# A two-layer diffusion trunk on one core: modulation weights in units of 2048 columns, four 32-column products side by side, x loaded first

## The chip, the cores and the metric

The kernel runs on one core of a Trainium2 chip. The metric is the device time of one execution in microseconds (us). Beside the plain runs there is one profiled execution, from which all rows below come.

## What is computed

A trunk of two layers over 512 tokens of width 1024, with 256 context tokens as a prefix. Cut to what matters here:

```python
for i in range(DEPTH):                       # 2
    m = silu(c) @ ada_w[i] + ada_b[i]        # 1024 x 6144; c is one row
    sh1, sc1, g1, sh2, sc2, g2 = split(m, 6)
    a = rmsnorm(h, norm_mix_w[i]) * (1 + sc1) + sh1
    if i == 0:                               # the context has a row of its own, c_ctx
        mc = silu(c_ctx) @ ada_w[i] + ada_b[i]
        ac = rmsnorm(ctx, norm_mix_w[i]) * (1 + csc1) + csh1
        y = even_mixer(a, ac, ...)           # gated 31-tap convolution beside 8-head latent attention
    else:
        y = short_conv_mixer(a, ...)
    h = h + g1 * y
    f = rmsnorm(h, norm_ffn_w[i]) * (1 + sc2) + sh2
    h = h + g2 * moe_ffn(f, ...)             # 64 experts, top 6, one shared expert
return rmsnorm(h, final_norm_w)
```

Everything is fp32. `ada_w` is 2 x 1024 x 6144, some 50 MB.

## The kernel before

Each engine has its own program, and semaphores tie them together. SP (SyncE) issues the large loads in order, POOL (GpSimd) the small loads and the stores. Nothing reorders the work within a queue: an instruction that waits holds back all behind it.

**Modulation.** The 12288 columns of `ada_w` are taken in 24 chunks of 512, eight products each: the stationary operand `csil[:, :, k]` has two columns (the rows c and c_ctx), the moving one is `adaw[:, m % 2, k, :]`, 128 x 512 (`ada_part`, line 624). The sums land on PSUM partitions 0 and 1. VectorE adds the bias chunk to them (`ada_row_of`, line 1215) into `mrow`, POOL stores the chunk in the DRAM tensor `modulation` (`store_rows`, line 484), and rows or columns of it are loaded again when they are used: `acol` (shift and scale by column, line 493), `g1b`, `a2b`, `b2b`, `g2b` (rows spread over the partitions, line 496). `adaw` has two slots of 2 MB; SP's `load_ada` (lines 334 and 335) loads a chunk and its bias as soon as the row of the chunk two before is done.

**Where the chunks stand.** Chunks 0 to 3 (shift and scale of the first norm) come first in TensorE's program, then the transposes of the convolution weights, then the transposes of the normed rows `rn` (line 652, for each of eight k one part of x and one of the context, in two PSUM banks by turns). ScalarE copies each transpose out with scale and shift applied (`aT`, line 985), so that it waits for `acol`. SP's order there is c, c_ctx, chunks 0 and 1, x (`h`), context (`hc`), chunks 2 and 3, the latent weights. ScalarE squares the rows of x and context once both are there (line 973), VectorE makes `rn` (line 1232).

Then TensorE projects to the latent (line 664), to the rotary key (line 670) and to the gated convolution input (line 680, four pairs), computes chunks 4 to 7 into banks 4 and 5, transposes the latents (lines 693 to 700) and makes the values (line 709).

**Attention** is a loop of 32 steps, 8 heads of 4 query tiles. In step n TensorE makes at t = 2 the next head's keys (line 720, banks 6 and 7, 64 partitions) and queries (line 725, bank 5), then the scores of step n + 1 (line 738), a quarter of a chunk (line 624), waits for the exponential of step n, transposes the probabilities (line 766, banks 6 and 7), computes another quarter of the chunk, waits for ScalarE's copy of the transposes (`pT`, line 1035), and multiplies with the values (PV, line 773). At t = 2 both quarters stand behind the transposes. A chunk takes two steps, so chunks 8 to 23 fill the loop. VectorE per step: the row maximum of the next scores (line 1289), four taps of the convolution (line 1272), the reciprocal, the scaled output (line 1306), and every second step a modulation row; at t = 2 also the rotary half of the next head's queries (lines 1283 to 1285, 32 partitions). POOL stores each chunk; after chunk 11 it loads layer 0's rows.

Behind the loop come the mean and variance of the convolution, the output projection (line 799, weights in the two slots of `adaw`), the residual on VectorE, which first scales `a2b` (line 1338), and the experts, and then layer 1 in the same manner.

Of the kernel before, what the change touches and what calls it, by code (L numbers as in the profile page):

```python
# [6 lines left out]
P = 128  # L7
# [26 lines left out]
UNIT = KC // 2 * 2 * DE  # L34


def build(nc, a, out, scratch):
# [7 lines left out]
    with stack:  # L45
# [4 lines left out]

        h = keep("h", [P, TT, D])
# [9 lines left out]
        csil = keep("csil", [P, 2, KC])  # L61
        acol = keep("acol", [P, 2, 2, KC])
        nwcol = keep("nwcol", [P, DEPTH, KC])
        g1b = keep("g1b", [P, D])
# [3 lines left out]
        def region():  # L68

            return ExitStack()  # L70


# [26 lines left out]
        mrow = keep("mrow", [2, 2, HB])  # L99
        adab = keep("adab", [2, 2, HB])  # L100
# [27 lines left out]
        hc = m0e("hc", [P, TC, D])  # L128
        r0e.close()
# [101 lines left out]
        c_in = sem("c_in"); x_in = sem("x_in"); hc_in = sem("hc_in"); const_in = sem("const_in"); rows_in = sem("rows_in")  # L231
        q_const = sem("q_const"); pool_set = sem("pool_set")
        ada_in = both("ada_in"); ada_ps = sem("ada_ps"); ada_row = sem("ada_row")
# [10 lines left out]
        u_ps = sem("u_ps"); sg_out = sem("sg_out"); v_out = sem("v_out")  # L244
# [75 lines left out]
        CHUNKS = 2 * NSEC  # L320
        FIRST = 4
        MID = 4
# [3 lines left out]
        def _(sp):  # L326
            sp.dma_start(ccol[:, 0, :], c.rearrange("a (p k) -> (a p) k", k=KC)).then_inc(c_in, 16)
            sp.dma_start(ccol[:, 1, :], c_ctx.rearrange("(p k) -> p k", k=KC)).then_inc(c_in, 16)
            def load_ada(m):

                l, n = m // CHUNKS, m % CHUNKS
# [3 lines left out]
                sp.dma_start(adab[:, m % 2, :], a["ada_b"][l:l + 1, n * HB:(n + 1) * HB].partition_broadcast(2).rearrange("p a d -> p (a d)")).then_inc(ada_in[m % 2], 16)  # L335

            for m in range(2):
                load_ada(m)
            sp.dma_start(h[:, :, :], x[0].rearrange("(t p) d -> p t d", p=P)).then_inc(x_in, 16)
            sp.dma_start(hc[:, :, :], ctx_in[0].rearrange("(t p) d -> p t d", p=P)).then_inc(hc_in, 16)  # L340
            for m in range(2, FIRST):
                load_ada(m)
            sp.dma_start(wlat[:, :, 0:LAT], win_d[:, :, 2 * CONV:]).then_inc(wlat_in, 16)
            sp.wait_ge(acol_in, 32)
            for ci in range(CC):
# [4 lines left out]
                if ci == 1:  # L350
                    sp.dma_start(wuq[:, :, :, 0:NOPE + ROPE], a["ev_w_uq"][0].rearrange("(p j) h d -> p j h d", j=2)).then_inc(wu_in, 16)
                    sp.dma_start(wukv[:, :, :], a["ev_w_ukv"][0]).then_inc(wu_in, 16)
                    load_ada(FIRST)
                    load_ada(FIRST + 1)
            for m in range(FIRST + 2, DEPTH * CHUNKS):
                load_ada(m)
            wo0v = wo0.rearrange("p b k n -> p (b k n)").rearrange("p (c n) -> p c n", n=D)
            sp.wait_ge(ada_row, DEPTH * CHUNKS - 1)
            sp.dma_start(wo0v[:, 0:CC, :], a["ev_w_out"][0, CONV:, :].rearrange("(p c) n -> p c n", c=CC)).then_inc(woa_in, 16)
            sp.wait_ge(ada_row, DEPTH * CHUNKS)  # L360
# [14 lines left out]
            def experts(l):  # L375
# [3 lines left out]
                for b in range(2):  # L379
                    sp.wait_ge(mod_st[b], 16 * CHUNKS * DEPTH // 2)  # L380
# [82 lines left out]
        def _(pool):  # L463
            for dst, name in ((ident, "k_ident"), (before, "k_before"), (rope, "k_rope")):
                pool.dma_start(dst[:, :], a[name]).then_inc(const_in, 16)
            pool.dma_start(crow[0:TAPS, :], a["ev_conv_w"][0].rearrange("t a n -> t (a n)")).then_inc(rows_in, 16)
            for j, name in enumerate(("ev_conv_b", "ev_ln_w", "ev_ln_b")):
                pool.dma_start(crow[TAPS + j:TAPS + j + 1, :], a[name]).then_inc(rows_in, 16)
            pool.dma_start(orow[:, :], a["od_conv_w"][0].rearrange("t a n -> t (a n)")).then_inc(rows_in, 16)
            pool.dma_start(qnw[:, :], a["ev_q_norm_w"].rearrange("a (p j) -> p (a j)", j=2)).then_inc(q_const, 16)  # L470
            pool.dma_start(kvw[:, :], a["ev_kv_norm_w"].rearrange("a p -> p a")).then_inc(q_const, 16)
            pool.dma_start(nwcol[:, :, :], a["norm_mix_w"].rearrange("l (p k) -> p l k", k=KC)).then_inc(q_const, 16)
            nc.gpsimd.memset(ones[:, :], 1.0).then_inc(pool_set, 1)
# [6 lines left out]
            def store_rows(m0, m1):  # L480
                for m in range(m0, m1):
                    pool.wait_ge(ada_row, m + 1)
                    n = m % CHUNKS
                    pool.dma_start(M_dram[m // CHUNKS][:, n * HB:(n + 1) * HB], mrow[:, m % 2, :]).then_inc(mod_st[m % 2], 16)

            def rows_stored(m):

                for b in range(2):
                    pool.wait_ge(mod_st[b], 16 * m // 2)
# [12 lines left out]

            store_rows(0, FIRST)
            rows_stored(FIRST)
# [20 lines left out]
            pool.wait_ge(pool_set, 7)  # L525
# [5 lines left out]
            store_rows(FIRST, CHUNKS)  # L531
            rows_stored(CHUNKS)
# [3 lines left out]
            store_rows(CHUNKS, DEPTH * CHUNKS)  # L536
            rows_stored(DEPTH * CHUNKS)
            pool.wait_ge(t_out, 2 * KC)
# [71 lines left out]
        def _(pe):  # L610
# [8 lines left out]
            def ada_part(m, k0, k1, o):  # L619

                if k0 == 0:
                    pe.wait_ge(ada_in[m % 2], 32 * (m // 2 + 1))
                for k in range(k0, k1):
                    ins = mmul(o[0:2, :], csil[:, :, k], adaw[:, m % 2, k, :], start=(k == 0), stop=(k == KC - 1))  # L624
                if k1 == KC:
                    ins.then_inc(ada_ps, 1)

            pe.wait_ge(csil_ok, 1)
            for m in range(FIRST):
# [989 lines left out]
```

## Time and profile before

| | us |
|---|---|
| median of 3 runs | 2314.91 |
| lowest and highest | 2313.16, 2316.81 |
| the profiled execution | 2318.33 |
| its span, first to last instruction | 2316.2 |
| TensorE busy | 2072.9 (89%) |
| VectorE busy | 1648.6 (71%) |
| ScalarE busy | 1295.1 (56%) |
| GpSimd busy | 501.6 (22%) |

PE is TensorE's matmul, PEld its weight loads, DVE VectorE, ACT ScalarE, SPq and POOLq the queues of SP and POOL. A row of the timeline is a run of like instructions: start, duration, engine, line, operation, what is written and read, count, and in brackets how long the engine sat idle before it and what ended that. An fp32 product shows as two matmul records. Matmul ends are modelled and may reach into the next record; the distance between starts is the better measure.

### The profile page before, as it was taken

What the parts mean: (1) busy time and instruction counts of PE and PEld (TensorE: products, weight loads), DVE (VectorE), ACT (ScalarE), POOL (GpSimd) and SP (SyncE); (2) the same over time, 40 slices, a digit from 0 to 9 for tenths busy, and PEclk for the clock granted to TensorE, in tenths of its full rate; (3) what the DMA queues carried; (4) which work ended last, traced back from release to release, by engine and by line L of the source; (5) the groups of instructions that cost most, each with busy time, mean ns of one, the idle gap of its engine ahead of it and who ended that gap; (6) DMA issues with size and microseconds to landing.
All of it is one profiled execution on the core that took longest, in us unless ns stands there. A gap on an engine that the chain in (4) does not pass through costs nothing.

```text
span 2316.2 us, 31785 instructions
## 1 busy us (share of the span) xinstructions
PE 2072.9 (89%) x8950; PEld 1499.4 (65%) x8950; DVE 1648.6 (71%) x2180; ACT 1295.1 (56%) x1914; POOL 501.6 (22%) x608
## 2 busy tenths in 40 slices
PE   6998999997889999999999089988899999999970
PEld 1532444444778888888887068647688888888860
DVE  1002666634689999999997743346799999999968
ACT  1202222223078888888887132121688888888861
POOL 2000000002023333333332300002133333333313
PEclk8899999998899999999999589988899999999985
DMA  6314344322289999999998823021899999999955
GB/s 246 125 37 146 134 167 144 112 73 105 84 311 377 383 381 384 370 373 374 364 375 315 303 67 106 1 96 35 305 369 363 378 393 396 384 379 378 369 199 227
DMA packets 204400, 586.54 MB, mean 253 GB/s; under 512 B 41117, under 2 KB 74989, under 8 KB 185280
## 3 DMA queue, kind: packets, MB, share of 16 engines
q1 hardware_dynamic: 164176, 529.62, 61.7%
q0 software_dynamic: 40176, 56.30, 6.7%
q8 instruction: 28, 0.46, 0.1%
q14 instruction: 20, 0.16, 0.0%
HBM read 597.20 MB, written 74.55 MB: 290 GB/s over the span
## 4 chain that ended last, share of the span: by engine, by line
PE 86%; DVE 9%; ACT 2%; DMA 2%; issue 1%; SPq 0%; POOL 0%; DVEq 0%; ACTq 0%; POOLq 0%
PE pp L615 18%; PE pp L617 18%; PE pp L616 18%; PE pp L624 7%; PE pp L914 5%; PE pp L799 5%; DVE acc L1535 4%; PE pp L680 2%; PE pp L773 2%; PE pp L738 2%; PE pp L858 1%; PE pp L664 1%; DMA adab<-in_ada_b 1%; PE pp L766 1%; PE pp L899 1%
## 5 line engine op out<-in xcount | busy, mean ns | idle before, releaser
L1367 DVE TENSOR_TENSOR wl<-adaw,wh 128x1024 fp32r<-128x1024 f32 x520 | 613.5, 1220 | 42.5 <-ACT wh L1071 41.9
L1071 ACT ACTIVATE wh<-adaw 128x1024 fp32r<-128x1024 f32 x532 | 540.5, 1084 | 12.9 <-PE pp L617 12.9
L615 PE MATMUL pp<-wh,xTh 128*128 128x512 f32 x1040 | 420.2, 404 | 8.2 <-DVE wl L1367 8.2
L617 PE MATMUL pp<-wh,xTl 128*128 128x512 f32 x1040 | 409.7, 394 | 0.0
L616 PE MATMUL pp<-wl,xTh 128*128 128x512 f32 x1040 | 407.9, 392 | 0.0
L1367 DVE TENSOR_TENSOR wl<-raw,wh 128x1024 fp32r<-128x1024 f32 x260 | 307.1, 1222 | 39.1 <-ACT wh L1071 38.9
L579 POOL DMA_INDIRECT rows_of_experts<-yo,yid x130 | 137.3, 1056 | 717.4 <-ACT yo L1123 690.1
L1071 ACT ACTIVATE wh<-raw 128x1024 fp32r<-128x1024 f32 x260 | 263.4, 1079 | 0.0
L615 PE MATMUL pp<-wh,hTh 128*128 128x512 f32 x552 | 231.4, 419 | 18.9 <-DVE hTl L1380 10.0
L615 PEld LDWEIGHTS pp<-wh,xTh 128*128 128x128 f32 x1040 | 198.4, 191 | 45.5 <-issue 4.3
L617 PEld LDWEIGHTS pp<-wh,xTl 128*128 128x128 f32 x1040 | 196.9, 189 | 43.2
L616 PEld LDWEIGHTS pp<-wl,xTh 128*128 128x128 f32 x1040 | 197.5, 190 | 37.4
L617 PE MATMUL pp<-wh,hTl 128*128 128x512 f32 x552 | 221.1, 401 | 0.0
L1115 ACT ACTIVATE xTh<-pp 128x512 fp32r<-128x512 f32 x260 | 141.4, 596 | 141.9 <-PE pp L914 141.9
L616 PE MATMUL pp<-wl,hTh 128*128 128x512 f32 x552 | 219.6, 398 | 0.0
L624 PE MATMUL pp<-adaw,csil 128*2 128x512 f32 x384 | 181.4, 612 | 18.2 <-DMA adab<-in_ada_b 18.2
L568 POOL DMA_INDIRECT xg<-rows_for_experts,xid x130 | 150.2, 1156 | 117.1 <-POOL xid L564 107.5
L1496 DVE TENSOR_TENSOR xTl<-pp,xTh 128x512 fp32r<-128x512 f32 x260 | 165.9, 677 | 2.1 <-ACT xTh L1115 2.1
L914 PEld LDWEIGHTS pp<-ident,xg 128*128 128x128 f32 x1040 | 136.4, 192 | 11.0 <-DMA xg<-rows_for_experts,xid 0.4
L914 PE MATMUL pp<-ident,xg 128*128 128x128 f32 x1040 | 136.9, 275 | 0.0
L615 PEld LDWEIGHTS pp<-wh,hTh 128*128 128x128 f32 x552 | 106.5, 193 | 39.4 <-issue 10.5
L617 PEld LDWEIGHTS pp<-wh,hTl 128*128 128x128 f32 x552 | 105.7, 192 | 23.6
(274 smaller groups left out, 2759.1 us busy)
## 6 DMA issues: line engine op xcount, KB each, us to landing
adaw<-in_exp_w_gate SPq DMA_DIRECT2D x195, 512.0 KB, 5.4
adaw<-in_exp_w_up SPq DMA_DIRECT2D x195, 512.0 KB, 6.9
adaw<-in_exp_w_down SPq DMA_DIRECT2D x65, 1024.0 KB, 7.5
raw<-in_exp_w_down SPq DMA_DIRECT2D x65, 1024.0 KB, 7.4
adaw<-in_ada_w SPq DMA_DIRECT2D x24, 2048.0 KB
raw<-in_exp_w_gate SPq DMA_DIRECT2D x65, 512.0 KB, 4.8
raw<-in_exp_w_up SPq DMA_DIRECT2D x65, 512.0 KB, 6.8
yl<-rows_of_experts SPq DMA_DIRECT2D x16, 1536.0 KB, 9.4
```

Of the source, the lines that this page charges most:

```text
L568: nc.gpsimd.indirect_dma_start(xg[:, b, :], None, F_dram[l][:, :], bass.IndirectOffsetOnAxis(ap=xid[:, b:b + 1], axis=0), bounds_check=N - ...
L579: nc.gpsimd.indirect_dma_start(Y_dram[l][:, :], bass.IndirectOffsetOnAxis(ap=yid[:, b:b + 1], axis=0), yo[:, b, :], None, bounds_check=N * ...
L615: mmul(o, lh, rh, start=start, stop=False)
L616: mmul(o, lh, rl, start=False, stop=False)
L617: return mmul(o, ll, rh, start=False, stop=stop)
L624: ins = mmul(o[0:2, :], csil[:, :, k], adaw[:, m % 2, k, :], start=(k == 0), stop=(k == KC - 1))
L799: ins = mmul(bank(base + n % 2), left(k, t), wv[:, k, half * HB:(half + 1) * HB], start=(k == 0), stop=(k == KC - 1))
L914: ins = nc.tensor.transpose(bank(g)[:, k * P:(k + 1) * P], xg[:, b, kk:D:KC], ident[:, :])
L1071: nc.scalar.activation(wh[:, u, cols], raw(r)[:, cols], ACT.Copy).then_inc(s["whd" if u == 2 else "whg"], 1)
L1115: nc.scalar.activation(xTh[:, b, g * KC // 2:(g + 1) * KC // 2, :].rearrange("p k n -> p (k n)"), bank(g), ACT.Copy).then_inc(s["x_hi"], 1)
L1367: ins = V.tensor_tensor(wl[:, u, cols], raw(r)[:, cols], wh[:, u, cols].bitcast(f32), ALU.subtract)
L1496: V.tensor_tensor(xTl[:, b, part, :].rearrange("p k n -> p (k n)"), bank(g), xTh[:, b, part, :].rearrange("p k n -> p (k n)").bitcast(f32) ...
```

## The change

Modulation is taken in 6 groups of 2048 columns, each in 4 units of two k; a unit is 2 MB as a chunk was, with rows of 8 KB. For each k four products run into partitions 0 to 31, 32 to 63, 64 to 95 and 96 to 127 of bank 5, one for each 512 columns of the group. Their stationary operand is padded to 32 columns by zeros. One row addition over 128 partitions ends a group, and four stores take its rows to DRAM. The bias is loaded once, ahead, into all groups' places (`adab`, in the space of g1b, a2b and others), so layer 0's rows are loaded after the last group.

The order ahead of the first layer changes: SP loads x, unit 0, the context, units 1 to 3 (2 and 3 into space of later weights), the latent weights. The transposes of `rn` go through four banks and are copied out unscaled; units 1 to 3 stand between and behind them; then VectorE (tokens) and ScalarE (context) apply scale and shift to `aT` in place. Units 4 to 7 stand where chunks 4 to 7 stood. In attention the part of a unit ahead of the wait for the exponential is gone, and half a unit stands behind the transposes of every step. The two parts of a head's keys go to partitions 0 to 63 and 64 to 127 of bank 6, and the queries to bank 7.

```diff
+SUPER = 4 * HB
+SUPERS = 6 * D // SUPER
+ADA_UNITS = KC // 2
-        csil = keep("csil", [P, 2, KC])
+        csil = keep("csil", [P, KC, 32])
-        mrow = keep("mrow", [2, 2, HB])
-        adab = keep("adab", [2, 2, HB])
+        mrow = keep("mrow", [P, 2, HB])
+        adab = ra.enter_context(nc.sbuf_tensor("adab", [P, SUPERS * DEPTH, HB], f32))
...
             def load_ada(m):
-                if m >= 2:
-                    sp.wait_ge(ada_row, m - 1)
-                sp.dma_start(adaw[:, m % 2, :, :], adaw_d[l][:, :, n * HB:(n + 1) * HB]).then_inc(ada_in[m % 2], 16)
-                sp.dma_start(adab[:, m % 2, :], ...)
-            for m in range(2):
-                load_ada(m)
+                if m >= 4:
+                    sp.wait_ge(ada_used, 4 * (m - 3 if m < 6 else m - 1))
+                sp.dma_start(ada_slots[:, m % 2, :, :], ada_source(m)).then_inc(ada_in[m % 2], 16)
             sp.dma_start(h[:, :, :], ...)
+            load_ada(0)
             sp.dma_start(hc[:, :, :], ...)
-            for m in range(2, FIRST):
-                load_ada(m)
+            load_ada(1)
+            sp.dma_start(ada_wab, ada_source(2)).then_inc(ada_in[2], 16)
+            sp.dma_start(ada_wuq, ada_source(3)[:, 0, :]).then_inc(ada_in[3], 16)
+            sp.dma_start(adax[:, :], ada_source(3)[:, 1, :]).then_inc(ada_in[3], 16)
...
# POOL
+            nc.gpsimd.memset(csil[:, :, :], 0.0).then_inc(pool_set, 1)
...
+            nc.gpsimd.memset(adab[:, :, :], 0.0).then_inc(pool_set, 1)
+            for j in range(4):
+                pool.dma_start(adab[32 * j:32 * j + 2, :, :], ada_bias[j:j + 1, :, :]...).then_inc(q_const, 16)
-            store_rows(0, FIRST)
+            store_rows(0)
...
-            store_rows(FIRST, CHUNKS)
+            for s in range(1, DEPTH * SUPERS):
+                store_rows(s)
             load_row(0, G1, g1b, g1_in)
             load_ffn_rows(0)
             load_row(0, G2, g2b, g2_in)
-            store_rows(CHUNKS, DEPTH * CHUNKS)
...
# TensorE
-            def ada_part(m, k0, k1, o):
-                for k in range(k0, k1):
-                    ins = mmul(o[0:2, :], csil[:, :, k], adaw[:, m % 2, k, :], start=(k == 0), stop=(k == KC - 1))
+            def ada_half(m, kk):
+                s, k = m // ADA_UNITS, 2 * (m % ADA_UNITS) + kk
+                if kk == 0:
+                    pe.wait_ge(*ada_arrived(m))
+                if k == 0 and s:
+                    pe.wait_ge(ada_row, s)
+                for j in range(4):
+                    ins = mmul(bank(5)[32 * j:32 * (j + 1), :], csil[:, k, :], ada_weights(m, kk)[:, j * HB:(j + 1) * HB], start=(k == 0), stop=(k == KC - 1))
+                    if kk:
+                        ins.then_inc(ada_used, 1)
-            for m in range(FIRST):
-                ada_part(m, 0, KC, bank(m % 2))
-            pe.wait_ge(ada_row, FIRST)
+            ada_half(0, 0)
+            ada_half(0, 1)
...
-                        ins = nc.tensor.transpose(bank(n % 2)[:, t * P:(t + 1) * P], rn[...], ident[:, :])
+                        ins = nc.tensor.transpose(bank(n % 4)[:, t * P:(t + 1) * P], rn[...], ident[:, :])
+                if k % 4 == 3:
+                    m = k // 4 + 1
+                    ada_half(m, 0)
+                    ada_half(m, 1)
+            ada_half(3, 0)
+            ada_half(3, 1)
-            pe.wait_ge(t_out, 2 * KC)
+            pe.wait_ge(rn_done, TT + TC + KC)
+            pe.wait_ge(t_out, 3 * KC)
...
-            for m in range(FIRST, FIRST + MID):
-                ada_part(m, 0, KC, bank(4 + m % 2))
+            for m in range(ADA_UNITS, MID):
+                ada_half(m, 0)
+                ada_half(m, 1)
...
-                for n0, nn in ((0, HB), (HB, KEYS - HB)):
-                    ins = mmul(pp[3][0:NOPE, n0:n0 + nn], wukv[:, hd, 0:NOPE], ckvT[:, n0:n0 + nn], start=True, stop=True)
+                for row0, n0, nn in ((0, 0, HB), (NOPE, HB, KEYS - HB)):
+                    mmul(bank(6)[row0:row0 + NOPE, 0:nn], wukv[:, hd, 0:NOPE], ckvT[:, n0:n0 + nn], start=True, stop=True).then_inc(kn_ps, 1)
...
-                if early:
-                    ada_part(m, k0, k0 + early, bank(5))
                 pe.wait_ge(ex, n + 1)
...
-                ada_part(m, k0 + early, k0 + KC // 2, bank(5))
+                ada_half(MID + n // 2, n % 2)
...
# ScalarE
-                    nc.scalar.activation(o, bank(n % 2)[:, 0:width], ACT.Identity, scale=acol[...], bias=acol[...]).then_inc(t_out, 1)
+                    nc.scalar.activation(o, bank(n % 4)[:, 0:width], ACT.Copy).then_inc(t_out, 1)
+            act.wait_ge(acol_in, 32)
+            act.wait_ge(ada_col, 1)
+            act.wait_ge(t_out, 2 * KC)
+            for k in range(KC):
+                nc.scalar.activation(aT[:, k, 0:NCTX], aT[:, k, 0:NCTX], ACT.Identity, scale=acol[...], bias=acol[...]).then_inc(t_out, 1)
...
# VectorE
-            def ada_row_of(m, src):
-                V.tensor_tensor(mrow[:, m % 2, :], src[0:2, :], adab[:, m % 2, :], ALU.add).then_inc(ada_row, 1)
+            def ada_row_of(s):
+                V.tensor_tensor(mrow[:, s % 2, :], bank(5), adab[:, s, :], ALU.add).then_inc(ada_row, 1)
...
+            ada_row_of(0)
+            column_gains(0)
+            for k in range(KC):
+                V.tensor_scalar(aT[:, k, NCTX:], aT[:, k, NCTX:], acol[:, 1, 0, k:k + 1], acol[:, 0, 0, k:k + 1], ALU.mult, ALU.add).then_inc(rn_done, 1)
...
-                if n % 2:
-                    ada_row_of(FIRST + MID + n // 2, bank(5))
                 dve.wait_ge(pv_ps, n + 1)
                 V.tensor_scalar(oo[...], bank(4)[:, 0:VH], ...).then_inc(o_out, 1)
+                if n % 8 == 7:
+                    ada_row_of(2 + n // 8)
```

## Rows read from the trace of the kernel before

**Rows 1.** The page: the chain by line, and the group of line 624.

```profile
PE pp L615 18%; PE pp L617 18%; PE pp L616 18%; PE pp L624 7%; PE pp L914 5%; PE pp L799 5%; DVE acc L1535 4%; PE pp L680 2%; PE pp L773 2%; PE pp L738 2%; PE pp L858 1%; PE pp L664 1%; DMA adab<-in_ada_b 1%; PE pp L766 1%; PE pp L899 1%
...
L624 PE MATMUL pp<-adaw,csil 128*2 128x512 f32 x384 | 181.4, 612 | 18.2 <-DMA adab<-in_ada_b 18.2
```

**Rows 2.** The chain in order of time in attention: start us, us, what.

```profile
249.83 1.48 PE pp L773 x12
251.31 1.35 PE pp L738 x4
252.66 1.81 PE pp L624 x4
254.47 0.81 PE pp L766 x6
255.28 1.81 PE pp L624 x4
...
265.82 1.43 PE pp L720 x4
267.25 1.93 PE pp L725 x4
...
269.21 0.69 DVE rt L1283
...
271.48 0.84 PE pp L766 x6
272.33 3.53 PE pp L624 x8
```

**Rows 3.** The timeline of an ordinary attention step, VectorE and ScalarE.

```profile
252.70 0.96 DVE L1289 TENSOR_REDUCE stat<-pp 128x1 f32<-128x768 f32 x1 [1.06 <-PE pp L738]
...
253.57 3.11 DVE L1272 SCALAR_TENSOR_TENSOR cy<-vpad,cvw,cy 128x512 f32<-128x512 f32 x4
...
255.31 0.81 ACT L1035 ACTIVATE pT<-pp 128x768 f32<-128x768 f32 x1 [5.56 <-PE pp L766]
...
258.68 0.28 DVE L1306 TENSOR_SCALAR oo<-pp,stat 128x64 f32<-128x64 f32 x1 [1.80 <-PE pp L773]
```

**Rows 4.** The timeline ahead of the first projection.

```profile
26.01 1.06 ACT L973 ACTIVATE rn<-h 128x1024 f32<-128x1024 f32 x1 [22.70 <-DMA hc<-in_ctx]
...
32.00 16.79 PE L624 MATMUL pp<-adaw,csil 128*2 128x512 f32 x32 [3.04 <-DMA adab<-in_ada_b]
...
36.56 1.41 DVE L1232 TENSOR_SCALAR rn<-hc,rstd 128x1024 f32<-128x1024 f32 x2
...
48.82 0.68 DVE L1215 TENSOR_TENSOR mrow<-pp,adab 2x512 f32<-2x512 f32 x1 [6.19 <-PE pp L624]
...
55.17 1.24 ACT L985 ACTIVATE aT<-pp,acol 128x512 f32<-128x512 f32 x2 [21.30 <-DVE acol L1221]
...
56.00 1.55 PE L652 MATMUL pp<-ident,rn 128*128 128x128 f32 x6 [4.56 <-ACT aT L985]
...
70.37 26.95 PE L664 MATMUL pp<-wlat,aT 128*128 128x384 f32 x96 [0.90 <-ACT aT L985]
```

**Rows 5.** The timeline between the gated projections and attention.

```profile
167.81 13.90 PE L624 MATMUL pp<-adaw,csil 128*2 128x512 f32 x32
...
175.58 0.54 SPq L334 DMA_DIRECT2D adaw<-in_ada_w  x1
...
184.03 15.59 PE L624 MATMUL pp<-adaw,csil 128*2 128x512 f32 x32 [2.32 <-DMA adab<-in_ada_b]
```

**Rows 6.** Busy time by stretch; the last three: granted clock, DMA share, GB/s.

```profile
20.00:25.00 5.00, 5.00 (x13) 1.00 (x12) 0.68 (x1) 0.00 (x0) 0.55 (x1) 1.00 0.93 360
```

**Rows 7.** The timeline behind the attention loop, POOL and VectorE.

```profile
477.96 0.51 POOL L484 DMA_DIRECT2D modulation<-mrow  x1 [12.42 <-DVE mrow L1215]
...
483.94 1.46 POOL L493 DMA_DIRECT2D acol<-modulation  x2 [5.47 <-issue]
...
496.59 1.22 DVE L1338 SCALAR_TENSOR_TENSOR a2b<-a2b,nrow 128x1024 f32<-128x1024 f32 x1
```

More of the change, by code:

```diff
@@ L128, in build @@
         hc = m0e("hc", [P, TC, D])
+        adax = m0e("adax", [P, SUPER])
         r0e.close()
@@ L228, in build @@
         bank = lambda i: pp[i // 2][:, (i % 2) * HB:(i % 2 + 1) * HB]
[L231 removed]
+        c_in = sem("c_in"); x_in = sem("x_in"); hc_in = sem("hc_in"); const_in = sem("const_in")
         q_const = sem("q_const"); pool_set = sem("pool_set")
[L233 removed]
+        ada_in = [sem(f"ada_in_{b}") for b in range(4)]; ada_used = sem("ada_used"); ada_row = sem("ada_row")
         mod_st = both("mod_st"); acol_in = sem("acol_in"); ada_col = sem("ada_col"); g1_in = sem("g1_in"); ab_in = sem("ab_in"); g2_in = sem("g2_in")
@@ L478, in _, with store_rows @@
             nc.gpsimd.iota(pair_val[:, :, :], pattern=[[8 * P, TT], [1, 8]], base=-EMPTY, channel_multiplier=8, allow_small_or_imprecise_dtypes=True).then_inc(pool_set, 1)
[L480 to L489, printed above, removed]
+            def store_rows(s):
+                pool.wait_ge(ada_row, s + 1)
+                for j in range(4):
+                    col = s % SUPERS * SUPER + j * HB
+                    pool.dma_start(M_dram[s // SUPERS][:, col:col + HB], mrow[32 * j:32 * j + 2, s % 2, :]).then_inc(mod_st[s % 2], 16)
             def load_columns(l):
@@ L529, in _ @@
                 nc.gpsimd.tensor_copy(kT[NOPE:NOPE + ROPE, b, :], krT[NOPE:NOPE + ROPE, :]).then_inc(kr_copy, 1)
-            store_rows(FIRST, CHUNKS)
-            rows_stored(CHUNKS)
+            for s in range(1, DEPTH * SUPERS):
+                store_rows(s)
+            for b in range(2):
+                pool.wait_ge(mod_st[b], 64 * DEPTH * SUPERS // 2)
             load_row(0, G1, g1b, g1_in)
@@ L750, in _ @@
                     scores(n + 1)
-                m, k0 = FIRST + MID + n // 2, n % 2 * KC // 2
-                early = KC // 4 if t != 2 else 0
-                if n % 2 == 0 and early:
-                    pe.wait_ge(ada_row, m)
-                if early:
-                    ada_part(m, k0, k0 + early, bank(5))
                 pe.wait_ge(ex, n + 1)
@@ L1222, in column_gains @@
                 ins.then_inc(ada_col, 1)
-            for m in range(2):
-                ada_row_of(m, bank(m % 2))
             dve.wait_ge(sq_done, TT + TC)
@@ L1232, in _ @@
                 V.tensor_scalar(rn[:, t, :], h[:, t, :] if t < TT else hc[:, t - TT, :], rstd[:, t:t + 1], None, ALU.mult).then_inc(rn_done, 1)
-            for m in range(2, FIRST):
-                ada_row_of(m, bank(m % 2))
-            column_gains(0)
             dve.wait_ge(cw_ps, 1)
@@ L1261, in _ @@
                 V.tensor_tensor(vpad[:, ci, PAD:PAD + N], bank(6), csg[:, ci % 2, :], ALU.mult).then_inc(v_out, 1)
-            for m in range(FIRST, FIRST + MID):
-                ada_row_of(m, bank(4 + m % 2))
+            ada_row_of(1)
             def conv_steps():
```

144 lines of the change are left out of this document (75 added, 69 removed).

## The prediction

> **What bounds the kernel now.** I read three views, in this order. First the page's chain by line and its costliest groups: TensorE carries most of the chain, its largest shares are the expert matmuls (lines 615 to 617), which the change leaves alone, and 7% are the modulation products of line 624 [rows 1]. There are 192 such products and 384 records, so each fp32 product is two records, one after the other. They stand in three places: ahead of the first layer, between the gated projections and attention, and inside attention.
>
> Second, the chain in order of time through attention. An ordinary step is TensorE end to end: PV 1.48, scores 1.35, four records 1.81, transposes 0.81, four records 1.81, together 7.26 us [rows 2]. Half of every step is line 624. A step that also makes the next head's keys and queries goes 1.43, 1.93, a stretch until the transposes at 271.48 in which VectorE makes the rotary half of the query, 0.84, eight records 3.53, and 1.48: from 265.82 to 277.34, 11.5 us [rows 2]. There are 32 steps, 7 with a head. Third, the timeline around that chain: in an ordinary step VectorE works 0.96 + 3.11 + 0.28 and a short reciprocal, some 4.55 us, and ScalarE's copy of the transposed probabilities takes 0.81 [rows 3]. Both lie beside TensorE today, with slack.
>
> Ahead of the first layer the chain is: two chunks, a load, two more chunks (32 records in 16.8 us from 32.00), row addition at 48.82, a store and reload, modulated copies from 55.17, first projection at 70.37 [rows 4]. The normed rows were done at 37.97 and waited.
>
> **The change, part by part.** *Products.* Their number (192) and columns (512 each) stay. New is that four stand in different 32-column strips of the array. No row shows two strips at work at once, so their cost is bounded from both sides. Above: as today, eight records at 0.44 us, 3.53 [rows 2]. Below: all four at once, two record times, 0.9; less is excluded, as each product still streams its own 512 columns twice. I take a value between, from order: the two records of a product use the same strip and follow one another, and the program gives A A B B C C D D. If TensorE starts records in program order, as in every row read, B's first starts only when A's second does: A's second runs beside B's first, and so on. Eight records then take five record times, 2.15 us, and a unit of sixteen takes nine, 3.9, when another half follows at once.
>
> *Attention.* The early quarter ahead of the wait for the exponential goes, and the whole half stands behind the transposes, where TensorE must wait for ScalarE's copy anyway (0.81 and its signals, 0.9). A step becomes 1.35 + 0.85 + 2.15 + 1.48 and some 0.1 of gaps, 5.95: 1.3 less, 25 times, 32.5 us. VectorE's 4.55 still fits. In a head step the key projection's two parts go into the two halves of the columns: between 0.86 (overlapped) and 1.43 (as now); I take 0.9 in the same spirit. Then 0.9 + 1.93 + 2.25 (query) + 0.85 + 2.15 + 1.48 = 9.6, 1.9 less, 7 times, 13. ScalarE's key copy in two pieces costs some 0.2 more beside the query's 2.1: nothing. Sum -46. A unit's slot is free from its second half until three steps on, 3 x 5.95 - 2.15 = 15.7 us; a 2 MB load takes 8.4 (issued 175.58, used 184.03 [rows 5]): no wait.
>
> *Between projections and attention.* Today two chunks, 2.32 of waiting, two chunks: 167.81 to 199.62, 31.8 us [rows 5]. After: units 4 and 5 are there, 3.9 + 3.7. Unit 6's load starts when 4 is read (3.9), lands 8.4 later at 12.3; unit 7's follows in the queue, 2.1 MB at 360 GB/s [rows 6] is 5.8, so about 18; with 3.9 for it and 1 to 2 of slower records after an idle stretch, about 23. Gain 9. What is late next is the load: even free products would leave about 18. The stretch waits in TensorE's queue ahead of the latent transposes, which nothing else can pass.
>
> *Ahead of the first layer.* SP's queue now has x, one unit, the context, then three units and the latent weights. The context, last to land ahead of the norms, has one 2.1 MB transfer less in front of it: 26.0 - 5.8 = 20.2. From it to the last normed row it was 12.0 (26.01 to 37.97 [rows 4]): 32.2. Raw transposes of four k at 1.55 (slow clock, as now [rows 4]; 0.81 in attention): 38.4. Unit 1: 3.9 and up to 3 for slow records (16.8 for 32 [rows 4] against 13.90 [rows 5]): 44.8. Four more k at the copies' pace: 50.5. Units 2 and 3: 17 record times, 7.4: 57.9. The units land some 5.8 apart behind the context, at 26, 32 and 38, each ahead of its use. From row addition to the modulated copies it took 6.35 (48.82 to 55.17); four stores instead of one add three issues of 0.51 [rows 7]; and the modulation is now a pass of its own, eight VectorE operations of half of 0.70, 2.9, with ScalarE's context half beside it: 10.9 together. The first projection starts near 68.8 instead of 70.4: gain 2, between a gain of 8 and a loss of 8. POOL's longer start (a bias fill and four bias loads) is hidden, as its next work is the store near 58. The gated weights wait for the reloaded columns as before; they are needed 37 us after that.
>
> *The end of attention.* Gate and shift rows of both layers are now loaded only after the last of the six rows: POOL's queue then holds four stores, five row loads and the column load. The last single store was issued at 477.96 and seen landed at 483.94, beside a weight load [rows 7]. I count from 478.4, the end of that issue and of the loop. Four stores from +1.2, landed by about +7.5, loads issued by +10, landed by +16 (the store's 6); VectorE asks for them at 496.59, +18.2 [rows 7]. Covered by some 2 us, and by as much again as the first product follows later; uncovered it costs what it is late, at most some 4.
>
> Of counted increments the Trainium skill (TensorE: Matmul & The Clock Gate, Part 3, the per-tile semaphore tail) says that they serialize, about 26 ns each; four on every second half would by its fit give an estimate of 0.08 us more than one, under 2 us over 24 units. No row here shows it, and by it the time would be some 2 us later.
>
> **Sum.** -46 - 9 - 2 = -57. The profiled execution took 2318.3 (span 2316.2 and 2.1 around it), 3.4 above the median 2314.9. So 2261 for such an execution, 2258 for the median. A measurement of this kernel tells about 0.2%, 4.6 us, from no change.
>
> **Rivals.** *Full overlap*: the four strips take each its own pair, with no order between strips. For it: nothing ties strips together but the order of records. Against: no row shows one record pass another. A half then takes 0.9, hidden under ScalarE's copy; an ordinary step is 4.65, just above VectorE's 4.55, which becomes the second bound; 25 x 2.6 + 7 x 3.15 = 87. Between projections and attention the loads leave 18: 14. The front gains 8. Together -109: 2206. The Trainium skill states this way out (same page, Part 3, the span model): tiles cost one matmul and about 4 ns for each further one; no row here has such tiles.
>
> *No overlap, and slower*: the strips share what limits a record (the stream of 4-byte columns), so a half stays 3.53. Its place is the front: 38.4 + 9.9 + 5.7 + 13.9 + 10.9 = 78.8, 8.4 later than today, as the separate modulation pass and three more stores are then paid with nothing against them. Attention keeps 7.26; the middle gains 2.5 (units 4 and 5 load ahead). Sum +6: 2321. It decides once a half takes over about 3.4. For it: the records' length is the same for 2 as for 128 output columns (four in 1.81 and 1.93 [rows 2]), so it is the stream that costs; against: each strip could be fed on its own. This is also the case that the change does not do what its words say.
>
> *Partial overlap*, a half of 2.7 or so: attention gains about 25, the sum 30: 2285.
>
> **How the numbers follow.** Staggered pairs 0.46, full overlap 0.27, none 0.19, partial 0.08. The likeliest gives 2258; its own range is 2245 to 2276 (front between -8 and +5, middle -11 to -5, attention -52 to -38). The range reaches down to full overlap with its bound and up over the staggered case: 2195 to 2282, leaving out none and part of partial. None lies at 2321 with some 5 us either way: 0.12 slower, 0.06 the same. Faster 0.82.
>
> **What would show it.** In attention the distance from one scores group to the next: 5.95 right, 4.65 full overlap, 7.3 none; eight records of a half spanning 2.15, 0.9 or 3.5. Between projections and attention a wait of 4 to 6 us for a weight load that stands there in every case but none. First projection near 69. The row loads landed ahead of VectorE's scale of them. Wrong if steps are bound by VectorE, or if the front is later than today with overlapped strips.

## The result, and the profile after

| | before | after |
|---|---|---|
| median of 4 runs each, us | 2314.03 (2312.28 to 2316.81) | 2196.71 (2194.14 to 2198.09) |
| the profiled execution, its span | 2318.33, 2316.2 | 2198.09, 2196.3 |
| TensorE, VectorE, ScalarE busy | 2072.9, 1648.6, 1295.1 | 1930.8, 1637.3, 1296.7 |

The ratio is 0.9491, with a 95% interval of 0.9477 to 0.9505: 117 us less. The forecast of 2258 had half of that. The time is inside the range only because the range was drawn down to the rival of full overlap: it is what that rival gave, 2206, less 9 us.

The chain by line on the page of the changed kernel. The modulation products (now line 652) hold 2% of the chain, where line 624 held 7% [rows 1].

```profile
PE pp L640 19%; PE pp L642 19%; PE pp L641 19%; PE pp L932 5%; PE pp L817 5%; DVE acc L1557 4%; PE pp L711 3%; PE pp L791 2%; PE pp L652 2%; PE pp L764 1%; PE pp L876 1%; PE pp L695 1%; PE pp L784 1%; PE pp L917 1%; DMA hc<-in_ctx 1%
```

The chain in order of time through two ordinary attention steps and one that makes a head (start, duration, what), to be laid beside [rows 2]:

```profile
211.69 1.34 PE pp L764 x4
213.03 0.66 PE pp L784 x6
213.69 0.99 PE pp L652 x8
214.69 1.48 PE pp L791 x12
216.17 1.34 PE pp L764 x4
...
219.17 1.48 PE pp L791 x12
220.65 1.00 PE pp L749 x3
221.65 1.93 PE pp L751 x4
...
225.88 0.84 PE pp L784 x6
226.72 1.00 PE pp L652 x8
227.72 1.48 PE pp L791 x12
```

From one scores group (line 764) to the next it is 4.48 us, where it was 7.26. The half unit, eight records, takes 0.99; before, the two quarters took 3.6. A head step takes 8.55 from PV to PV (219.17 to 227.72), where it took 11.5.

The timeline of one such step, with what runs beside the half unit:

```profile
209.14 0.16 PEld L652 LDWEIGHTS pp<-adaw,csil 128*32 128x32 f32 x8 [0.17 <-issue]
209.14 1.07 PE L652 MATMUL pp<-adaw,csil 128*32 128x512 f32 x8
209.25 0.81 ACT L1058 ACTIVATE pT<-pp 128x768 f32<-128x768 f32 x1 [2.79 <-PE pp L784]
209.47 3.10 DVE L1294 SCALAR_TENSOR_TENSOR cy<-vpad,cvw,cy 128x512 f32<-128x512 f32 x4
```

All eight weight loads are busy for 0.16 us together, and the half ends about when ScalarE's copy ends (209.25 + 0.81). Record by record, the trace has the first four records, one from each product, 6 to 7 ns apart from 209.140 on, and the four second ones as close together 0.454 us later. VectorE's parts (0.96, 3.10, a reciprocal of 0.16, 0.28) make 4.50, as before [rows 3]: it has almost no idle time left.

The chain ahead of the first projection, beside [rows 4]:

```profile
33.32 5.38 PE pp L676 x24
38.71 2.15 PE pp L652 x16
40.86 3.03 PE pp L676 x24
43.88 3.69 PE pp L652 x32
...
47.68 0.70 DVE mrow L1238
...
55.23 3.75 DVE aT L1262 x8
...
59.42 15.65 PE pp L695 x42
```

The first projection starts at 59.42 in place of 70.37. The context is there some 5 us sooner, the row addition at 47.68 in place of 48.82, and the transposes already lie behind.

The timeline between the gated projections and attention, TensorE and SP's queue, beside [rows 5]:

```profile
156.22 3.64 PE L652 MATMUL pp<-adaw,csil 128*32 128x512 f32 x32
165.61 3.58 PE L652 MATMUL pp<-adaw,csil 128*32 128x512 f32 x16 [5.75 <-DMA adaw<-in_ada_w]
170.58 1.93 PE L652 MATMUL pp<-adaw,csil 128*32 128x512 f32 x16 [1.39 <-DMA adaw<-in_ada_w]
172.44 1.22 PE L723 MATMUL pp<-ident,cqs 128*128 128x128 f32 x8
...
158.28 14.73 SPq L357 DMA_DIRECT2D adaw<-in_ada_w  x4
```

16.2 us in place of 31.7, and 7.1 of them are waits for loads.

The timeline behind the attention loop, POOL and VectorE, beside [rows 7]:

```profile
361.54 1.98 POOL L513 DMA_DIRECT2D modulation<-mrow  x4 [35.92 <-DVE mrow L1238]
...
378.46 1.22 DVE L1360 SCALAR_TENSOR_TENSOR a2b<-a2b,nrow 128x1024 f32<-128x1024 f32 x1
```

VectorE's scale at 378.46 has no idle time in front of it: the late row loads cost nothing.

By stage, as distances of starts in the chains of the two profiled executions:

| stage | before | after | change | forecast |
|---|---|---|---|---|
| start to first projection | 70.37 | 59.42 | -10.95 | -2 |
| projections to the middle units | 97.5 | 96.9 | -0.6 | 0 |
| middle units | 31.7 | 16.2 | -15.5 | -9 |
| from there to the first scores | 15.3 | 14.7 | -0.5 | 0 |
| attention loop | 263.5 | 173.0 | -90.5 | -46 |
| loop to the second part of the output projection | 20.15 | 20.15 | 0 | 0 |
| the rest | | | -1.8 | 0 |

### The profile page after: what moved, and what is told of

The parts are those of the page before. It is cut to its first block, busy times and chain, and to the rows that moved or that the text cites. A ratio compares the mean times of both kernels' runs of the same rounds, so it can differ in the third digit from the quotient of the medians.

```text
span 2196.3 us, 31763 instructions
## 1 busy us (share of the span) xinstructions
PE 1930.8 (88%) x8950; PEld 1478.0 (67%) x8950; DVE 1637.3 (75%) x2170; ACT 1296.7 (59%) x1930; POOL 502.0 (23%) x614
## 4 chain that ended last, share of the span: by engine, by line
PE 84%; DVE 10%; ACT 2%; DMA 2%; issue 1%; POOL 0%; SPq 0%; DVEq 0%; ACTq 0%; POOLq 0%
PE pp L640 19%; PE pp L642 19%; PE pp L641 19%; PE pp L932 5%; PE pp L817 5%; DVE acc L1557 4%; PE pp L711 3%; PE pp L791 2%; PE pp L652 2%; PE pp L764 1%; PE pp L876 1%; PE pp L695 1%; PE pp L784 1%; PE pp L917 1%; DMA hc<-in_ctx 1%
## 5 line engine op out<-in xcount | busy, mean ns | idle before, releaser
L641 PEld LDWEIGHTS pp<-wl,hTh 128*128 128x128 f32 x552 | 106.6, 193 | 17.8
```

Source lines behind the costliest of these rows:

```text
L641: mmul(o, lh, rl, start=False, stop=False)
```

## The experiments

The theory after the result: the four column strips run side by side at no cost, each with its own two records, and everything else follows from the half of 0.99 us. Line numbers are each kernel's own. "Before" had a median of 2314.46 beside the first four runs, 2315.11 beside the next four, 2318.28 beside the three after them, 2313.97 beside the last.

**Everything in one strip.** The products from the second k of each group on all add into partitions 0 to 31, so the group's sums are mixed; number, shapes and order of the products are the same.

```diff
+row0 = 32 * j if k == 0 else 0
-ins = mmul(bank(5)[32 * j:32 * (j + 1), :], csil[:, k, :], ...)
+ins = mmul(bank(5)[row0:row0 + 32, :], csil[:, k, :], ...)
```

> The changed kernel, but from the second k of each group on all four products go to the first strip (the sums of the four are mixed there; the other strips keep the first k's product). Number, size, order and loads of the products stay. Theory (the gain is the overlap of the strips): a half takes 8 records one after the other, 3.4 to 3.5 us instead of 0.99, in 28 of the 32 attention steps: +2.5 each, +71; the middle computes 4 units serially instead of waiting for loads, +10; the front +10 to +15: 2285 to 2300 in all. Rival (the gain is the new order of loads and waits, not the strips): under 2215, a half stays near 1 us.

Measured: 2271.34 (one execution). The chain in order of time, an ordinary step:

```profile
240.27 0.66 PE pp L785 x6
240.93 3.55 PE pp L653 x8
244.48 1.48 PE pp L792 x12
```

A half of eight records takes 3.55 and an ordinary step 7.04 (238.93 to 245.96); the first half of a group, still in four strips, takes 1.02. The first projection starts at 73.93, 14.5 later than in the changed kernel, and the output projection at 469.2 in place of 371.1: 98 later, inside the 88 to 103 that the theory expected for the whole. The whole is only 75 longer, below that, as the mixed modulation routes other tokens: the experts behind it have 1024 and 544 records in each of their groups in place of 1040 and 552, and from that point to the end the kernel takes 25 us less. So the time of the whole is not to be read here, the stages are. They give the overlap 98 us.

**Strip by strip.** In the eight units ahead of attention, the program gives both products of strip 0, then both of strip 1, and so on.

```diff
-for j in range(4):          # for each k
+for j in range(4):
+    for kk in range(2):
```

> The changed kernel, but in the 8 units ahead of attention the program goes through both k of one strip before the next strip (A1 A2 B1 B2 C1 C2 D1 D2, each two records) instead of k by k. Attention is unchanged. Theory (each strip takes its own records in turn, whatever stands between them in the program): a unit stays 4 record times, 1.7 to 1.9 us, first records of all four strips within 0.1 us of each other; the whole time stays within 2 us. Rival (records start in program order, the prediction's step): a strip's first record starts only when the last of the strip before has started, 13 record times, 5.6 us for a unit, some 3.7 more for each of the units that no load hides: +10 to +15 us in all.

Measured: 2194.69 (one execution). The timeline of TensorE, a unit ahead of the first projection and the two between projections and attention:

```profile
43.95 1.94 PE L665 MATMUL pp<-wab,csil 128*32 128x512 f32 x16
...
156.27 3.68 PE L665 MATMUL pp<-adaw,csil 128*32 128x512 f32 x32
```

Nothing changed: 1.94 for a unit, where one strip after the other in program order would take some 5.6. Record by record, the sixteen of the unit at 43.95 start in four sets of four, 13 ns apart within a set, at 43.946, 44.399, 44.828 and 45.258, and only the last set carries the count that the program puts on the second product of each strip. So the last strip's first product, seventh of the eight in the program, starts 0.04 us after the first strip's, ahead of the first strip's own second record at 44.399. The order of the program does not tie the strips together, and "staggered pairs" falls. The Trainium skill (TensorE: Matmul & The Clock Gate, Part 3) says that matmuls keep program order in start and end; for these records the trace differs, and the measurement decides.

**One strip alone in attention.** Of the units in attention only the last of the four products is left, so three quarters of groups 2 to 5 are not computed.

```diff
+if m >= MID and j < 3:
+    continue
```

> The changed kernel, but in attention only the fourth strip's product is computed (three quarters of the modulation of groups 2 to 5 are left out); loads, waits and row additions stay. Theory (four strips cost what one costs): a half goes from 0.99 to 0.9 or so, and as the copy of the probabilities takes as long, the step stays 4.4 to 4.48: 2190 to 2197 in all, ratio to the kernel before 0.947 to 0.949. Rival (the four strips share some of the stream, so that four cost more than one): a step falls to 4.2 or less: 2188 or less.

Measured: 2197.81 (2196.19 to 2198.88), ratio 0.9496 [0.948, 0.9512], 0.8 above the expected range and 1.1 above the kernel with all four, less than the spread of either. The chain in order of time:

```profile
211.35 0.98 PE pp L654 x2
212.33 1.48 PE pp L793 x12
```

Two records take 0.98, eight in four strips 0.99; three quarters of the modulation work in attention cost nothing that can be seen. As ScalarE's copy covers some 0.9 of a half, this row alone would not show a few tenths; the units ahead of attention, with no copy beside them, do: the sixteen records of the run before start within 1.35 us (43.946 to 45.298), in four sets some 0.43 apart, as four records of one strip would. The Trainium skill (same page and part, the span model) puts such tiles at one matmul's time and about 4 ns for each further tile. In kind the trace agrees: in the changed kernel records of different strips start 6 to 7 ns apart. Of the tail of counted increments, an estimate of 0.08 us in the prediction, nothing is seen on TensorE's path: in the changed kernel, behind the four counted records of unit 2, which start from 45.126 us on, unit 3 starts at 45.556, the 0.43 that lies between any two sets.

**The half ahead of the wait for the exponential**, so that it no longer lies beside ScalarE's copy.

```diff
+ada_half(MID + n // 2, n % 2)
 pe.wait_ge(ex, n + 1)
...
-ada_half(MID + n // 2, n % 2)
```

> The changed kernel, but the half unit of each attention step stands ahead of the wait for the exponential instead of behind the transposes. Theory (behind the transposes it is hidden under ScalarE's copy of 0.81): ordinary steps go from 4.48 to 5.3 to 5.4, 25 of them, +20 to +23; in the 7 head steps it falls into the wait for VectorE's query and costs under 0.3: 2216 to 2220 in all, ratio 0.957 to 0.960. Rival (the step is bound by VectorE's 4.5 us of work and the place on TensorE does not matter): 2196 to 2200.

Measured: 2226.12 (2222.72 to 2227.68), ratio 0.9612 [0.9596, 0.9628]. The chain in order of time, one step:

```profile
214.92 1.55 PE pp L791 x12
...
217.82 0.99 PE pp L652 x8
218.81 0.82 PE pp L785 x6
...
219.66 0.82 ACT pT L1058
```

The copy now stands in the chain. The step is 5.60 (214.92 to 220.52), 1.12 more, above the 5.3 to 5.4 expected: 0.88 for the copy and its signals, 0.16 for transposes that must end before the copy starts (0.82 in place of the 0.66 to the next start), 0.07 in PV. Some 25 such steps are 28 us of the 29 measured. So the half is hidden under the copy, and the copy under the half.

**Two units ahead of x**, as two chunks stood there before.

```diff
-load x; load_ada(0); load context; load_ada(1)
+load_ada(0); load_ada(1); load x; load context
```

> Both modulation units 0 and 1 are loaded ahead of x and the context, as the two chunks were before the change; nothing else differs. Theory (the front is a chain that starts when the context lands, and each 2.1 MB load ahead of it costs what the queue takes for it, some 5.0 us at the 420 GB/s seen after the change): the context lands 5 us later, near 26, the first projection near 64.4 in place of 59.4, and the median is near 2202. Rival (the front is set by TensorE's units and by the weight loads, so the order of x does not matter): first projection within 1 us of 59.4, median near 2197.

Measured: 2200.74 (2199.63 to 2204.32), ratio 0.9509 [0.9487, 0.9531]. The timeline of ScalarE's first square, and of the first projection:

```profile
26.67 1.06 ACT L992 ACTIVATE rn<-h 128x1024 f32<-128x1024 f32 x1 [23.33 <-DMA hc<-in_ctx]
...
64.88 26.32 PE L695 MATMUL pp<-wlat,aT 128*128 128x384 f32 x96 [12.01 <-DVE aT L1262]
```

The context lands 5.4 us later (26.67 against 21.30), and the first projection starts 5.5 later. The order of the loads has that much of the 10.95 us of this stage. The medians lie 4.0 apart, and the intervals of the ratios overlap, so it is the trace that shows it and not the whole time.

**Copies with scale and shift**, as before the change: units 1 to 3 in one block, then the transposes, and no pass of its own over `aT`.

```diff
+for m in range(1, ADA_UNITS):
+    ada_half(m, 0); ada_half(m, 1)
 for k in range(KC):          # the transposes
-    if k % 4 == 3: ...        # units 1 and 2 between, 3 behind
-    activation(o, bank(n % 4)[:, 0:width], ACT.Copy)
+    activation(o, bank(n % 4)[:, 0:width], ACT.Identity, scale=acol[...], bias=acol[...])
-V.tensor_scalar(aT[:, k, NCTX:], ...)      # and ScalarE's pass
```

> The transposes are again copied out with scale and shift in the copy itself, after the modulation columns are back; units 1 to 3 stand in one block ahead of them, and the separate pass of 3.7 us over the transposed rows is gone. Theory (transposes ahead of the columns and a pass afterwards are worth little against it: the pass costs 4 us, the copied-out transposes behind the columns cost about 6 to 7): first projection 1 to 3 us later than 59.4, median 2198 to 2200. Rival (raw transposes are what made the front 11 us shorter): first projection near 70, median near 2207.

Measured: 2194.69 (2190.09 to 2195.92), ratio 0.9481 [0.946, 0.9501]. The timeline of TensorE:

```profile
47.25 6.61 PE L679 MATMUL pp<-ident,rn 128*128 128x128 f32 x36 [7.20 <-ACT aT L1001]
55.67 24.45 PE L692 MATMUL pp<-wlat,aT 128*128 128x384 f32 x96 [1.80 <-issue]
...
181.56 5.46 PE L761 MATMUL pp<-kT,qT 96*128 96x512 f32 x8 [2.32 <-DVE qT L1297]
```

The theory and the rival both missed: the first projection is 3.75 earlier, not later. The units stand ahead of the transposes here, so that the row addition comes at 38.73 and not at 47.68; the transposes behind the columns, 9.25 us from the first copy at 46.42 to the projection, give back less than that. Two things were changed at once, the place of the units and the raw transposes; the last run below parts them. At the first scores the kernel is 5.66 ahead (181.56 against 187.22), but these eight records take 5.46 in place of 2.82, with a granted clock of 0.63 and 0.69 in 180 to 190 where the changed kernel has 1.00 (1.00 is 2.4 GHz, 0.50 is 1.2 GHz, and a value between is a stretch with both), and at the end of attention 3.4 is left. The medians of the two kernels lie too close to call this run alone a gain.

**A unit behind each gated projection**, in place of four in a block behind all.

```diff
 ins.then_inc(wab_used, 1)
+ada_half(ADA_UNITS + ci, 0); ada_half(ADA_UNITS + ci, 1)
...
-for m in range(ADA_UNITS, MID):
-    ada_half(m, 0); ada_half(m, 1)
```

> Units 4 to 7 no longer stand in one block behind the four gated projections: one unit follows each projection, where TensorE waits 1.5 us for VectorE, and where 14 us of projection lie between two units for the next load. Theory (the block of 16.2 us is 5.75 and 1.39 of waiting for loads, 3.6 of records at the slow clock after the wait, and units that could fill waits): three units cost 0.4 us each beyond the wait they fill, the fourth 1.9, together 3.2 in place of 16.2, so 13 less, median near 2184. Rival (the same stretch is bound behind it by something else, the normed latents or the loads of the latent weights): a gain under 4 us, median 2193 or more.

Measured: 2182.46 (2180.12 to 2182.96), ratio 0.9423 [0.9405, 0.944]. The timeline of TensorE:

```profile
108.64 1.92 PE L652 MATMUL pp<-adaw,csil 128*32 128x512 f32 x16
110.49 14.00 PE L711 MATMUL pp<-aT,wab 128*128 128x512 f32 x32
...
157.85 1.23 PE L722 MATMUL pp<-ident,cqs 128*128 128x128 f32 x8
```

No row has a wait in front of it: the units fill the 1.5 us in which TensorE waited for VectorE, and the loads have a projection's time. The latent transposes start at 157.85 in place of 172.44, and the gain is the theory's.

**Three convolution taps in a step** in place of four, the rest in a block behind the loop.

```diff
-for _ in range(4): next(conv, None)
+for _ in range(3): next(conv, None)
```

> VectorE computes three taps of the convolution in each attention step in place of four; the 28 left over follow the loop in one block (28 x 0.78 = 22 us). Theory (in an ordinary step of 4.48 us TensorE is full by itself, 1.35 + 0.66 + 0.99 + 1.48, and VectorE, 0.96 + 3.10 + 0.16 + 0.28, is equal to it by chance): the step stays at 4.4 to 4.5, and the time is some 15 to 22 us longer. Rival (VectorE sets the step): the step falls to about 3.75 to 4.0, the loop is 12 to 18 us shorter, and the time is within 8 us of 2197.

Measured: 2218.20 (one execution). The timeline of VectorE in one step:

```profile
234.32 0.96 DVE L1311 TENSOR_REDUCE stat<-pp 128x1 f32<-128x768 f32 x1 [0.18 <-PE pp L764]
235.20 2.31 DVE L1294 SCALAR_TENSOR_TENSOR cy<-vpad,cvw,cy 128x512 f32<-128x512 f32 x3
...
238.80 0.96 DVE L1311 TENSOR_REDUCE stat<-pp 128x1 f32<-128x768 f32 x1 [0.77 <-PE pp L764]
```

The step stays at 4.48 (234.32 to 238.80) while VectorE idles 0.77 in it, and the loop ends when it ended before; the 22 us are paid behind it. TensorE sets the step, and VectorE is equal to it by chance.

**The two edits together**, beside the units alone and the changed kernel as it is, on one chip.

> Two edits that were run alone, together: one of units 4 to 7 behind each gated projection, and the transposes copied out with scale and shift in the copy, with no separate pass. Theory (the two stretches follow one another and share no wait, so the gains add): the first projection starts near 55.5 and the latent transposes 14.5 us ahead of where they were; 14 for the units and 2 to 4 for the copies, median 2177 to 2181. Rival (what the front gains is lost again at a load, the gated weights or the latent weights, which are issued behind the modulation columns): median within 2 us of the 2182.5 of the units alone.

> The kernel with one unit behind each gated projection once more, unchanged, so that the combination stands beside it on the same chip. Theory and rival both: 2180 to 2185.

> The changed kernel as it is, beside the two others on the same chip. Theory and rival both: 2194 to 2199; the copies alone gave 2194.7 with a front that should be worth 2 to 4 us, which this run checks against the same chip.

| | median us | ratio to before |
|---|---|---|
| the two edits | 2178.12 (2177.55 to 2181.61) | 0.9402 [0.9387, 0.9416] |
| the units alone | 2183.66 (2181.54 to 2184.36) | 0.9417 [0.9402, 0.9431] |
| the changed kernel | 2195.80 (2195.29 to 2197.92) | 0.9476 [0.9462, 0.949] |

The timeline of TensorE with both edits:

```profile
153.80 1.23 PE L719 MATMUL pp<-ident,cqs 128*128 128x128 f32 x8
```

The gains add: 12.1 for the units, 5.5 more with the copies. The latent transposes start at 153.80, 18.6 ahead of the changed kernel, and 4.8 ahead of the units alone (158.55). The intervals of those two ratios overlap, so the whole times alone would leave the second gain open; the theory of 2 to 4 was too low for it.

**Units 1 to 3 first, transposes raw**, with units 4 to 7 behind the gated projections as above: the place of the units alone.

```diff
+for m in range(1, ADA_UNITS):
+    ada_half(m, 0); ada_half(m, 1)
 for k in range(KC):          # the transposes
-    if k % 4 == 3: ...        # units 1 and 2 between, 3 behind
```

> Units 1 to 3 stand in one block ahead of the transposes, as in the kernel with scaled copies, but the transposes stay raw with their separate pass; units 4 to 7 stand behind the gated projections. It tells apart the two things that the scaled copies changed together: the place of the units and the raw transposes. Theory (the units between the transposes are what delayed the row; raw transposes then run beside the row's way through DRAM and save time): row addition at 38.7, transposes and copies from 38.5 to some 47, columns back at 46.1, a pass of 4.2 behind it, so the first projection near 51.5, some 4 to 5 ahead of the two edits together, and a median of 2173 to 2177. Rival (raw transposes with a pass are no better in themselves): first projection at 56 or later, median 2178 or more.

Measured: 2176.00 (2174.48 to 2177.51), ratio 0.9402 [0.9385, 0.9419]. The timeline of TensorE:

```profile
39.49 6.30 PE L679 MATMUL pp<-ident,rn 128*128 128x128 f32 x48
...
51.64 27.10 PE L692 MATMUL pp<-wlat,aT 128*128 128x384 f32 x96 [5.85 <-DVE aT L1258]
```

VectorE's row addition, and for comparison the first projection of the units alone and of the two edits together:

```profile
39.76 0.69 DVE L1234 TENSOR_TENSOR mrow<-pp,adab 128x512 f32<-128x512 f32 x1 [6.28 <-PE pp L652]
```

```profile
59.18 26.18 PE L695 MATMUL pp<-wlat,aT 128*128 128x384 f32 x96 [11.96 <-DVE aT L1261]
```

```profile
56.15 24.45 PE L692 MATMUL pp<-wlat,aT 128*128 128x384 f32 x96 [1.74 <-issue]
```

The row addition is at 39.76, the transposes run while the row goes through DRAM and back, and the first projection starts at 51.64, 7.5 ahead of the same kernel with the units between (59.18) and 4.5 ahead of the scaled copies (56.15). So the raw transposes are worth having, and the units placed between them were what delayed the row. Of the 4.5 only part arrives: the projection takes 27.10 in place of 24.45, with a granted clock of 0.52 in 50 to 55 and 0.80 in 55 to 60. With the scaled copies it starts at 56.15, right behind the transposes and copies, and the clock is 1.00 in 55 to 60; here TensorE sat idle for 5.85 ahead of it. By the ratios to the kernel before, this version and the two edits together can't be told apart. Both beat the changed kernel by about 18 us.

## Why the prediction was wrong

**The step that failed** is "If TensorE starts records in program order, as in every row read, B's first starts only when A's second does", and so a half of "five record times, 2.15 us". The half takes 0.99, two record times and some 0.1, because each strip takes its own records in turn whatever the program's order [strip by strip], and four strips cost what one costs [one strip alone]. Without the overlap the front, the middle units and attention are together 98 us longer [everything in one strip]. The rows of before could not decide this: every modulation product there drove columns 0 and 1 of the same strip, so that "no row shows one record pass another" spoke of rows in which none could. It was taken as evidence against, and the likeliest case was given to the wrong side of it, 0.46 against 0.27.

**Attention**, forecast -46, measured -90.5. A step was put at 5.95, of which 1.16 is the half, 0.2 the transposes (0.66 to the next start, not 0.85) and 0.1 gaps that are not there: 4.48. A head step was put at 9.6 and takes 8.55, of which the half is again 1.16; keys (1.00), queries (1.93) and the rotary part (2.3) were right to 0.1. That the half would lie beside ScalarE's copy was right [the half ahead], as was that no load would be waited for. VectorE comes close to setting the step (4.50), as the rival of full overlap had it (4.55), and not with the slack of the forecast's 5.95; it does not set it [three taps].

**Between projections and attention**, forecast -9, measured -15.5 (31.7 to 16.2; the forecast's 31.8 took its start from the timeline and its end from the chain). The mechanism, a wait for loads that begin when a slot is read, was right, and its terms were mis-sized four times. Units 4 and 5 take 3.64 and not 7.6, so the next load is issued 2.1 after their start and not 3.9. It lands 7.3 later and not 8.4, and the one behind it follows after 4.97 and not 5.8. The last unit takes 1.9 and not 3.9 with 1 to 2 of slower records, again mostly the failed step. The rival's 18 us for free products carried the errors of the two loads as well.

**Ahead of the first projection**, forecast -2, measured -10.95. The context, forecast for 20.2, was there for the squares at 21.30; one load less in front of it is worth 5.4 [two units ahead of x], 5.8 was forecast. From the transposes' start to the row addition 25.7 was forecast (32.2 to 57.9), and it took 14.4 (33.32 to 47.68): three units in 5.8 and not 13.8, again the failed step, and transposes in 8.4 and not 11.9. The separate pass cost 3.75 and 0.44 behind it, where 2.9 was forecast. The place of the units between and behind the transposes was taken as given; with the units first, the stage is 7.5 us shorter still [units 1 to 3 first].

**The end of attention**, forecast 0, measured 0: 20.15 us in both. Stores, loads and the column load were covered as worked out.

So of 117 us the overlap of strips holds 98 by the run in one strip. In that run the first half of each of the six groups still ran in four strips, at 2.5 us less each (1.02 against 3.55). That of the first group would cost nothing, as TensorE idles for 6.8 us soon behind it, until the normed rows are there, so that an estimate for the whole overlap is 98 + 5 x 2.5, some 110. The order of the loads has 5 by its own run. Together that is 115 of the 117 (118 by the stages of the two profiled executions). The smaller parts, such as the key parts (1.00 for 1.43 in 7 steps) and the separate pass, share the rest with both signs and were not run alone.

## What to carry to other kernels

Products with few output rows that stream long operands can stand side by side in the column strips of the array, fp32 too; here four of 32 columns by 512 cost what one costs. Write the sums for that case before arguing from traces in which no two strips are at work. After a gain of that size, go through the places again: units in a block wait for their loads, and the same units spread over waits that exist anyway were worth another 12 us. Work that is moved ahead of a late value helps only if nothing placed with it delays that value: the units between the transposes held the row back by 8 us.

## What was not expected of the hardware

Products in different strips start out of the program's order, seventh beside first, while records of one strip stay 0.43 us apart. So the sentence ahead of the prediction that nothing reorders the work within a queue does not hold for them. The trace shows the order of starts; whether the engine's queue or an earlier step makes it was not tried. One thing speaks for the engine: the first records of neighbouring strips start 6 to 7 ns apart where two records of each strip stand between them in the program, and 13 ns apart where four do. That fits records which arrive in the program's order and then wait strip by strip; it is an argument and no test.

At the start the granted clock and the records disagree. Busy time by stretch of the changed kernel (the last three columns: granted clock, DMA share, GB/s):

```profile
20.00:25.00 5.00, 3.17 (x24) 1.14 (x16) 0.00 (x0) 3.70 (x7) 0.00 (x0) 1.00 1.01 420
```

Unit 0 runs from 18.56 to 22.2 and takes 3.64 us, twice the 1.92 of unit 2, while the clock reads 1.00 from 15 to 25. Why was not tried.

The loads ahead of the first layer, with rows of 8 KB, moved 420 and 423 GB/s in 20 to 30 us, and 360 was the rate of the forecast [rows 6]. That row was not the highest of the kernel before: it had 408 GB/s in 15 to 20 us, with no row of 8 KB. So it is not shown that the longer rows make the difference.
